# A hybrid decoder layer on eight cores: the last head pair, the causal mask and the order of the output units rearranged

**Profiler page.** One profiled execution on the slowest core, in us unless ns is written; L12 is line 12 of the kernel. 1 busy time (PEld: TensorE's weight loads), 2 busy tenths in 40 slices (PEclk: granted clock), 3 DMA queues, 4 the chain that ended last, 5 costly groups with the idle time before them and its releaser, 6 DMA issues.

```text
span 281.7 us, 3980 instructions; the slowest of 8 cores (280.7 to 281.7 us)
## 1 busy us (share of the span) xinstructions
PE 272.0 (97%) x1482; PEld 218.4 (78%) x1482; DVE 210.8 (75%) x263; ACT 193.7 (69%) x267; POOL 16.7 (6%) x39
## 2 busy tenths in 40 slices
PE   6999999999999999999999899999999999999994
PEld 6588868888888888888777648788888888887683
DVE  0769911999280109978897987999989999997896
ACT  2789302675610398986883879987888887879593
POOL 3000301000203000510000000000000000000000
PEclk9999999999999999999999999999999999999999
DMA  6899720022309999799999999999999999999202
GB/s 160 259 320 351 201 98 9 0 78 84 143 7 225 251 307 289 187 265 212 335 335 265 330 341 341 307 318 341 341 339 344 296 331 333 343 346 325 102 2 74
DMA packets 25283, 67.16 MB, mean 238 GB/s; under 512 B 2392, under 2 KB 7800, under 8 KB 25264
## 3 DMA queue, kind: packets, MB, share of 16 engines
q1 hardware_dynamic: 22928, 59.56, 65.5%
q0 software_dynamic: 2192, 7.08, 10.4%
q10 hardware_dynamic: 144, 0.26, 0.4%
HBM read 66.30 MB, written 0.56 MB: 237 GB/s over the span
## 4 chain that ended last, share of the span: by engine, by line
PE 84%; DVE 7%; ACT 4%; DMA 2%; issue 1%; ACTq 0%; DVEq 0%
PE ps L473 23%; PE ps L475 23%; PE ps L474 22%; DVE w_split L1236 3%; PE ps L675 3%; DMA head<-x_head 2%; PE ps L688 2%; ACT w_split L924 2%; PE ps L663 1%; PE ps L789 1%; PE ps L659 1%; PE ps L530 1%; PE ps L768 1%; PE ps L806 1%; PE ps L775 1%
## 5 line engine op out<-in xcount | busy, mean ns | idle before, releaser
L1236 DVE TENSOR_TENSOR w_split<-raw,w_split 128x1024 fp32r<-128x1024 f32 x31 | 37.3, 1221 | 21.9 <-ACT w_split L924 21.7
L1236 DVE TENSOR_TENSOR w_split<-raw_late,w_split 128x1024 fp32r<-128x1024 f32 x41 | 49.2, 1222 | 4.3 <-ACT w_split L924 3.4
L924 ACT ACTIVATE w_split<-raw_late 128x1024 fp32r<-128x1024 f32 x41 | 42.8, 1056 | 3.1 <-PE ps L475 3.0
L924 ACT ACTIVATE w_split<-raw 128x1024 fp32r<-128x1024 f32 x31 | 32.0, 1054 | 17.8 <-PE ps L475 17.7
L473 PE MATMUL ps<-w_split,h_t 128*128 128x512 f32 (+1 forms) x108 | 41.9, 388 | 0.0
L475 PE MATMUL ps<-w_split,h_t 128*128 128x512 f32 (+1 forms) x108 | 40.5, 375 | 0.0
L474 PE MATMUL ps<-w_split,h_t 128*128 128x512 f32 (+1 forms) x108 | 40.4, 374 | 0.0
L473 PE MATMUL ps<-w_split,xs 128*128 128x512 f32 x88 | 34.3, 390 | 0.0
L475 PE MATMUL ps<-w_split,xs 128*128 128x512 f32 x88 | 34.2, 389 | 0.0
L474 PE MATMUL ps<-w_split,xs 128*128 128x512 f32 x88 | 34.2, 389 | 0.0
L473 PE MATMUL ps<-xs,w_split 128*128 128x512 f32 x62 | 24.6, 397 | 0.0
(11 more groups left out here) (222 smaller groups left out, 484.8 us busy)
## 6 DMA issues: line engine op xcount, KB each, us to landing
raw_late<-weights SPq DMA_DIRECT2D x44, 512.0 KB, 17.4
raw<-weights SPq DMA_DIRECT2D x31, 512.0 KB, 15.8
raw_more<-weights SPq DMA_DIRECT2D x12, 512.0 KB, 18.2
raw_apart<-weights SPq DMA_DIRECT2D x8, 512.0 KB, 19.0
raw_late<-x_t SPq DMA_DIRECT2D x6, 512.0 KB, 12.7
raw_x<-weights SPq DMA_DIRECT2D x5, 512.0 KB, 16.8
bias<-c_scratch POOLq DMA_DIRECT2D x5, 512.0 KB, 12.6
raw<-weights SPq DMA_DIRECT2D x7, 256.0 KB, 12.7
```

What stands on the lines that cost most here:

```text
L924: ins = act.activation(as_slot(slot, w_split[SPLIT[n][0]][:, 0, :]), raw[slot], ACT.Copy)
L1236: ins = dve.tensor_tensor(as_slot(slot, w[:, 1, :]), raw[slot], as_slot(slot, w[:, 0, :].bitcast(fp32)), ALU.subtract)
```

**Timings so far.**

- time, median of 3 runs: 284.25 us (lowest 284.22)
- time of the profiled execution: 283.82 us
- its span (slowest core): 281.7 us
- span of the eight cores: 280.7 to 281.7 us
- TensorE busy: 272.0 us (97%)
- VectorE busy: 210.8 us (75%)
- ScalarE busy: 193.7 us (69%)
- GpSimd busy: 16.7 us (6%)
- share of TensorE in the chain that ended last: 84%

**Reference program.**

```python
z = rmsnorm(h, mix_pre_norm) @ w_in            # q, k, v, f_logit, g
log_f = log_sigmoid(f_logit + b_forget)
att = fox_attention(q, k, v, log_f)            # softmax(q k / 8 + c[t] - c[s], causal) v, 8 heads of 64
gm = chunked_spatial_gating(g, w_s, b_s, v_gain)
mixed = concat(rmsnorm(att, g_att), rmsnorm(gm, g_gm))
h = h + rmsnorm(mixed @ w_out, mix_post_norm)
a, b = split(rmsnorm(h, ffn_pre_norm) @ w_ffn_in)
h = h + rmsnorm((silu(a) * b) @ w_ffn_out, ffn_post_norm)
e = rmsnorm(p @ w_ple, ple_norm)
h = h + sigmoid(rmsnorm(h) @ w_ple_gate) * e
```

**Modification.**

- The additive causal mask was a TensorE product of the identity with `causal_bf` into the score bank. It is now added once to the last 128 columns of each head's bias row by GpSimd (`mask_row`), in rows 0 to 4 before the later bias rows are loaded, and in rows 5 to 7 after `gain_ffn_post` is requested. VectorE's `score` waits for that.
- The transposed probabilities of head 7 go to banks 0 and 1 in place of 4 and 5, and the output of the last pair to bank 4. ScalarE copies the second half of head 7, VectorE the others, in another order. The row sums are spread between the two halves of the last `attend`.
- ScalarE and VectorE split the units OUT_GM+3 and OUT_ATT at other places of their lists, and the attention gains are taken in two groups of pairs.
- At the gate, the square of h2 is taken before its last transposed rows are copied, the first half of the embedding is made before y2, and unit splits are placed anew.

```diff
         sem(n) for n in ("gain_mix_in", "gain_post_in", "gain_ffn_post_in", "gain_ple_in"))
     x_own_in = sem("x_own_in")
     wide_made = sem("wide_made")
+    masked = sem("masked")
     consts_made, ws_ready, wf_zeroed, wf_ready = (
         sem(n) for n in ("consts_made", "ws_ready", "wf_zeroed", "wf_ready"))
     act_step, dve_step = sem("act_step"), sem("dve_step")
...
 
     Y_BANKS = (7, 0)
 
-    LAST_ATT_BANK, SUMS_BANK, SQUARES_BANK = 1, 2, 3
+    LAST_ATT_BANK, SUMS_BANK, SQUARES_BANK = 4, 2, 3
+
+    def turned_bank(hd, half):
+
+        return half if hd == HEADS - 1 else 4 + half
     LAST = PAIRS - 1
 
     def att_at(pair):
...
                 src = c_scratch[hd:hd + 1, :].rearrange("o (k t) -> o k t", t=P)
                 pool.dma_start(bias[hd], src.partition_broadcast(P)).then_inc(bias_in[hd % 5], 16)
 
+            def mask_row(hd):
+                pool.wait_ge(bias_in[hd % 5], 16 * (hd // 5 + 1))
+                own = bias[hd][:, CHUNKS - 1, :]
+                pool.tensor_tensor(own, own, causal_bf[:, :], ALU.add).then_inc(masked, 1)
+
             for hd in range(HEADS):
                 if hd == 5:
+                    for row_in in range(hd):
+                        mask_row(row_in)
                     pool.wait_ge(unit_used, V_DONE)
                     pool.wait_ge(split_made, AT["w", U_GU] + 1)
                 if hd >= 5:
...
             row(gain_mix, gains[G_MIX:G_MIX + 1, D_ATT:D_MODEL], gain_mix_in)
             pool.wait_ge(unit_used, U_GU + 4)
             row(gain_ffn_post, gains[G_FFN_POST:G_FFN_POST + 1, :], gain_ffn_post_in)
+            for hd in range(5, HEADS):
+                mask_row(hd)
             pool.wait_ge(scored, 3)
             row(gain_post, gains[G_POST:G_POST + 1, :], gain_post_in)
             pool.wait_ge(p_turned, 2 * HEADS)
...
                     bank = 2 * (hd % 2) + c
                     tok = slice(c * BANK, (c + 1) * BANK)
                     nc.tensor.matmul(ps[:, bank, :], q_high[:, hd, :], keys[hd][:, tok], start=True, stop=False)
-                    if c == 1:
-                        nc.tensor.matmul(ps[:, bank, BANK - P:BANK], ident_bf[:, :], causal_bf[:, :],
-                                         start=False, stop=False)
                     mm = nc.tensor.matmul(ps[:, bank, :], q_low[:, hd, :], keys[hd][:, tok], start=False, stop=True)
                 mm.then_inc(scores_done, 1)
 
...
                     if hd == 0:
 
                         pe.wait_ge(gu_out, 1)
+                    elif hd == HEADS - 1:
+
+                        pe.wait_ge(scored, HEADS - 1)
                     else:
                         pe.wait_ge((p_first_moved, p_second_moved)[half], hd)
                     for kb in range(4 * half, 4 * half + 4):
-                        mm = nc.tensor.transpose(ps[:, 4 + half, kb % 4 * P:(kb % 4 + 1) * P],
+                        mm = nc.tensor.transpose(ps[:, turned_bank(hd, half), kb % 4 * P:(kb % 4 + 1) * P],
                                                  probs[hd % 3][:, kb * P:(kb + 1) * P], ident[:, :])
                     mm.then_inc(p_turned, 1)
 
...
                 if hd % 2 == 1 and hd < HEADS - 1:
                     attend(hd // 2)
 
-            def turn_gm():
+            def sums_and_gm():
+                spread_sums()
                 pe.wait_ge(gm_ready, 1)
                 turn(gv, 7, gm_turned)
 
-            spread_sums()
-            attend(LAST, turn_gm)
+            attend(LAST, sums_and_gm)
             pe.wait_ge(gm_split, 1)
             mixed_out(U_OUT_GM, 0, 0, mixed_rows(1))
             sum_channels()
...
                     act.wait_ge(gm_made, 1)
                     mean_square("gm", gm[:, :], junk_gm[:, :], D_GM, gm_squared)
             root("gm", gm_squared, gm_rooted)
-            high_units(U_OUT_GM + 4)
+            act.wait_ge(p_turned, 2 * HEADS)
+            act.wait_ge(pv_done, LAST)
+            act.activation(probs_t[1][:, 4:8, :], ps[:, turned_bank(HEADS - 1, 1), :].rearrange("p (k t) -> p k t", k=4),
+                           ACT.Copy).then_inc(p_second_moved, 1)
             act.wait_ge(sums_spread, 1)
             act.activation(spread[:, :, :].rearrange("p k t -> p (k t)"), ps[:, SUMS_BANK, :], ACT.Copy
                            ).then_inc(spread_ready, 1)
...
             high_units(U_OUT_ATT + 1)
             act.wait_ge(att_summed, 1)
             act.activation(att_root[:, :], ps[:, SQUARES_BANK, 0:P], ACT.Sqrt, bias=eps[:, 0:1]).then_inc(att_rooted, 1)
+            high_units(U_OUT_ATT + 2)
             for n in range(2):
                 pairs = slice(2 * n, 2 * n + 2)
                 act.wait_ge(att_ready, 2 * n + 2)
...
             root("y2", y2_squared, y2_rooted, parts=y_part)
             high_units(U_GATE + 3)
             first_rows(h2_turned, H2_BANKS[0], h2_first_made, lambda k: 1.0)
+            act.wait_ge(h2_ready, 4)
+            mean_square("h2", y_gm[:, :], junk[1][:, :], D_MODEL, h2_squared)
             for q in range(1, 4):
+                if q == 2:
+                    root("h2", h2_squared, h2_rooted)
                 act.wait_ge(h2_turned, q + 1)
                 act.activation(h_t[:, 0, 2 * q:2 * q + 2, :], ps[:, H2_BANKS[q], 0:2 * P].rearrange("p (k t) -> p k t", k=2),
                                ACT.Copy).then_inc(h2_high, 2)
             high_units(U_GATE + 4)
             act.wait_ge(h2_first_made, 2)
             act.activation(h_t[:, 0, 0:2, :], h_first[:, :, :], ACT.Copy).then_inc(h2_high, 2)
-            high_units(U_GATE + 6)
-            mean_square("h2", y_gm[:, :], junk[1][:, :], D_MODEL, h2_squared)
-            root("h2", h2_squared, h2_rooted)
             high_units(UNITS)
 
             step(act.activation(stat["e"][0], eps[:, 0:1], ACT.Sigmoid))
...
 
             def score(hd):
 
-                dve.wait_ge(bias_in[hd % 5], 16 * (hd // 5 + 1))
+                dve.wait_ge(masked, hd + 1)
                 if hd >= 3:
                     dve.wait_ge(p_turned, 2 * (hd - 2))
                 dve.wait_ge(scores_done, hd + 1)
...
             def move_first(hd):
                 dve.wait_ge(p_turned, 2 * hd + 1)
                 dve.wait_ge(pv_done, hd // 2)
-                dve.tensor_copy(probs_t[hd % 2][:, 0:4, :], ps[:, 4, :].rearrange("p (k t) -> p k t", k=4)
+                dve.tensor_copy(probs_t[hd % 2][:, 0:4, :], ps[:, turned_bank(hd, 0), :].rearrange("p (k t) -> p k t", k=4)
                                 ).then_inc(p_first_moved, 1)
 
             score(0)
...
                     dve.wait_ge(gu_out, 1)
                     dve.tensor_tensor(gm[:, :], gm[:, :], gu[:, :], ALU.mult).then_inc(gm_made, 1)
                 low_units(U_OUT_GM + pair)
-            for hd in (HEADS - 2, HEADS - 1):
-                move_first(hd)
-                move_second(hd)
-                if hd == HEADS - 2:
-                    dve.wait_ge(exped, HEADS)
-                    dve.reciprocal(row_inv[:, :], row_sum[:, :]).then_inc(sums_inverted, 1)
+            move_first(HEADS - 2)
+            move_first(HEADS - 1)
+            dve.wait_ge(exped, HEADS)
+            dve.reciprocal(row_inv[:, :], row_sum[:, :]).then_inc(sums_inverted, 1)
+            move_second(HEADS - 2)
 
 
             dve.wait_ge(gm_rooted, 1)
...
             dve.wait_ge(spread_ready, 1)
             for first, last in ((0, LAST), (LAST, PAIRS)):
                 if first == LAST:
-                    low_units(U_OUT_GM + 3)
                     dve.wait_ge(gm_high, 1)
                     dve.tensor_tensor(mix_t[1][:, 1, :, :], ps[:, 7, :].rearrange("p (k t) -> p k t", k=4),
                                       mix_t[1][:, 0, :, :].bitcast(fp32), ALU.subtract).then_inc(gm_split, 1)
                 dve.wait_ge(pv_done, last)
                 dve.tensor_tensor(att[:, first:last, :], ps[:, LAST_ATT_BANK if first == LAST else 6, first * P:last * P]
                                   .rearrange("p (k t) -> p k t", t=P), spread[:, first:last, :], ALU.mult).then_inc(att_made, 1)
-            low_units(U_OUT_ATT + 1)
+            low_units(U_OUT_GM + 4)
             dve.wait_ge(att_rooted, 1)
             step(dve.reciprocal(att_rstd[:, :], att_root[:, :]))
-            for pair in range(PAIRS):
-                dve.scalar_tensor_tensor(out=att_gained[:, pair, :], in0=att[:, pair, :], scalar=att_gain(pair),
-                                         in1=att_rstd[:, :], op0=ALU.mult, op1=ALU.mult).then_inc(att_ready, 1)
+
+            def gain_pairs(first, last):
+                for pair in range(first, last):
+                    dve.scalar_tensor_tensor(out=att_gained[:, pair, :], in0=att[:, pair, :], scalar=att_gain(pair),
+                                             in1=att_rstd[:, :], op0=ALU.mult, op1=ALU.mult).then_inc(att_ready, 1)
+
+            gain_pairs(0, 2)
+            low_units(U_OUT_ATT + 1)
             for n in range(2):
                 pairs = slice(2 * n, 2 * n + 2)
+                if n == 1:
```

(15 more changed lines are left out.)

**Forecast.** TensorE was taken to set the pace, with short waits between. Mask 0.6, last pair 0.4 and gate 0 summed to 1.0 us off 284.25, so 283.2 us was predicted, range 282.0 to 284.5 us.

**After the run.** Faster: a run takes 0.52% less time than it did.

The changed kernel takes 282.79 us (median of 4 runs, 282.27 to 282.88) against 284.4 us for the kernel before beside it (284.25 without an execution at 305.9 us, in which cores had a lower clock). The ratio is 0.9948, 95% interval 0.9934 to 0.9961, and leaves that execution out. In a second comparison it took 282.76 us against 283.99 us, ratio 0.9962 (0.9946 to 0.9977). So it is 0.4 to 0.5% faster.

A forecast was written before the change was run, and what follows sets the result against it.

The forecast's parts named there:

- The mask: Score stage: the mask product between two score products costs 0.07 us, eight times, 0.6 us, all on the chain.
- gm_t: Last pair: the sequence to gm_t loses a 1.13 us weight split ahead of it, so gm_t is ready about 0.5 us sooner.
- The new order of units: Last pair: two gains and a split (0.6 and 1.2 us) precede att_t's second half; 0.4 us kept in all, not 1.7.
- The gate: Gate stage: embedding half 0 (0.75 us) leaves VectorE's full queue, against two delays; counted 0, plus or minus 0.5 us.
- The delay of the second half of y_both: Gate stage: the weight split between the halves of y_both delays the second by about 0.4 us.
- The further delay from the h2 square: Gate stage: the h2 square (1.04 us) now precedes the rows, costing 0.3 to 0.4 us more.
- TensorE is the limit in the stage between: Stage between last pair and gate: TensorE sets the pace, so the earlier gain should pass through; no separate size given.

**Why the prediction was right, and which of its terms were not.**

The forecast was a kernel 1.0 us faster, at 283.2 us; measured were 282.79 us in one comparison (0.52% below the kernel before beside it) and 282.76 in another (0.38%). The stages named here are cut at instructions that all kernels have (first transpose of probabilities, VectorE's subtraction for gm_t, weight load of the first embedding product, first square of y2, first rows of y_gm, last y), and each is the median of the eight cores.

**The main cause is the way from the scores to the end of the output projection, which is 1.59 us shorter on every core** (24.02 + 13.57 us before, 23.09 + 12.91 after); the gate takes 0.24 us of that back, and 0.02 us is lost between. By parts: the mask 0.50 us (alone on GpSimd, the first stage took 23.52 us), the last pair's banks and copies with the weight split moved behind gm_t 0.43 us (alone, with the old order of units, 23.59 us), and the order of the output units 0.66 us (with it undone, 13.56 us instead of 12.90). The sum of the stages, 1.33 us, reaches the time of the whole change: the medians of the two comparisons are 1.5 and 1.2 us apart (one execution at 305.9 us left out).

- *The mask, said to cost 0.07 us in each of eight heads, 0.6 us.* The sum came out near, its working did not, and that is luck. From the first head's first score product to the second head's it took 1.05 us before and 0.93 with the mask on GpSimd, so the price is 0.12 us: the 0.07 ahead of the next product, and about 0.06 behind it, which was left out. Against that, nothing was kept between heads 1 and 2, and 0.14 us were lost between heads 6 and 7. From the first score product to gm_t's subtraction, the mask alone saved 0.62 us on 10 of 16 cores (two traces) and about 0.43 on the other 6; 0.50 us of it lie in the first stage, which has six of the eight heads. GpSimd's additions took 0.42 to 0.49 us each and were done in time: five of them between 95.7 and 104.7 us, the last at 128.72 us, for a row that VectorE first read at 141.09 us.
- *gm_t, said to be 0.5 us sooner because a weight split of 1.13 us no longer stands ahead of it.* Near: 0.43 us in the stage. But the split was not the larger part. Before, ScalarE's rounding of gm_t ended 23.84 us after the first transposes and VectorE's subtraction began at 24.02, so the split held it back by about 0.15 us. With the last pair alone the rounding ended at 23.55 us and the subtraction began at 23.58. The other 0.29 us are ScalarE's, which came sooner with the new banks and copies; the last transposes of probabilities ended 0.69 us sooner. No run parts the two.
- *The new order of units, said to cost part of the last pair's gain so that 0.4 us stay in all.* This is the step that failed: the term was mis-sized, and in sign too for this half. The last pair kept 1.09 us. The order does put two gains and a split ahead of the second half of att_t, as said. What the prediction missed is when this sequence starts. Before, the reciprocal for att_rstd stood behind a weight split and began at 153.76 us, though the root it needs was ready at 152.84:

```profile
152.49 0.35 ACT L1075 ACTIVATE att_root<-ps,eps 128x128 f32<-128x128 f32 x1
152.61 1.23 DVE L1236 TENSOR_TENSOR w_split<-raw_more,w_split 128x1024 fp32r<-128x1024 f32 x1 [1.52 <-ACT w_split L924]
153.76 0.95 DVE L1440 RECIPROCAL att_rstd<-att_root 128x128 f32<-128x128 f32 x1
```

  After, that split stands behind it, the root came at 151.72 + 0.35 us, and the reciprocal began at 152.10:

```profile
152.10 0.95 DVE L1457 RECIPROCAL att_rstd<-att_root 128x128 f32<-128x128 f32 x1 [0.34 <-ACT att_root L1092]
153.09 0.61 DVE L1461 SCALAR_TENSOR_TENSOR att_gained<-att,head,att_rstd 128x128 f32<-128x128 f32 x2
153.62 1.22 DVE L1255 TENSOR_TENSOR w_split<-raw_more,w_split 128x1024 fp32r<-128x1024 f32 x1
...
155.62 1.22 DVE L1255 TENSOR_TENSOR w_split<-raw_apart,w_split 128x1024 fp32r<-128x1024 f32 x1
156.75 0.42 DVE L1472 TENSOR_TENSOR att_t<-att_gained,att_t 128x256 fp32r<-128x256 f32 x1
```

  That is 1.66 us ahead, 0.76 of which come from the stage before (gm_t's products began at 149.06 instead of 149.82 us). It pays for the two items in front, and the split for the second att_t unit ends before att_t is ready, where before it began only at 157.31 and TensorE waited 0.71 us for it. The last pair with the old order of units, run beside the last pair with the new one, shows the same: the reciprocal began 0.92 us after its root instead of 0.03, and the wait of 0.71 us was back.
- *The gate, said to be 0 plus or minus 0.5.* 0.24 us slower. The delay of the second half of y_both, said to be 0.4 us, was 0.48; with this one split put back ahead of both halves it was gone, and the kernel took 282.35 us, less than the whole change's 282.76. The further delay from the h2 square, said to be 0.3 to 0.4 us, is there: TensorE's first product with h_t came 3.26 us after the first transposes of y_gm instead of 2.98. It does not reach the end. The last such product came only 0.09 us later, and from y_gm to the last y the stage is 0.24 us shorter with both the square ahead and the embedding away. These two weren't tried apart. At the very end the chain no longer runs through VectorE's queue but through TensorE's products. They fill it from 266.46 to 276.20 us, where before it followed VectorE from 268.81 us on.
- *"TensorE is the limit in the stage between, so the gain should pass through."* Right in both traces of each of the two kernels (97.78 to 97.82 us at the median), but not everywhere. With the last pair alone, on another chip, one core took 99.51 us there and its ScalarE waited for weights. This chance of failure was not named. The stage uses about 68 units of 512 KB in 97.8 us, 365 GB/s, and the page of the changed kernel has 306 to 353 GB/s in those slices, so the lead of the weights shrinks over the stage. By the Trainium skill, "HBM Reference", section Specifications (TRN2), two cores of a pair that both stream get about 358 GB/s each; the trace agrees, with a mean of 331 GB/s over the stage and all its slices below that.

What stays open is why the slowest core loses what the typical core gains. The last pair alone gave ratios of 1.0011 twice, on two chips, against about 0.9975 by its stages (1.09 us less 0.35 or so in y2). Its middle span over all cores and executions was 0.55 and 0.65 us below that of the kernel before, so most of the gain is real there; it is missing in the slowest of the eight cores, which sets the time. The traces show two things that can make a core the slowest. Weights landed late on 3 cores and on 1 with the last pair alone. And with the mask alone, the slowest core had lost its time at the start, with a granted clock of 0.67 of full from 9 to 12 us after a wait for x_head, and none in the feed-forward part. Only one execution of each has a trace, so how much either takes is argued, not shown.

Nor is it shown that coming sooner to the feed-forward stage brings the waits on, though the traces lean that way. On 24 cores of kernels that come there as late as the kernel before (two traces of it and one with the gate alone), every unit landed 1.05 us or more ahead of its split. With the mask or the last pair changed, it was less than 1 us on 20 of 64 cores. No trace of the kernel before was taken on the chips that had the waits; the gate alone ran on one of them and had none.

**What to carry to other kernels.**

Here one engine was 97% busy, and what was left lay in a few waits of half a microsecond at hand-overs and in eight small products. Price a new order by when its sequence starts, not only by what stands in it: an instruction whose operand was ready 0.9 us ago is the place to look. A filler such as a weight split belongs where its engine waits anyway; here that was ahead of the two halves of y_both and not between them, worth 0.47 us. And compare stages cut at common instructions, core by core; a part worth 0.5 us was plain there on every core, while the times of 12 executions told it from nothing on one chip and not on the other. The middle span over all cores and executions showed it on both.

**What was not expected of the hardware.**

The stages are the same within 0.1 us on all cores, wherever no core waits for weights, while whole times of the kernel before ran from 283.8 to 286.8 us on one chip. In the traces the cores differ at the start (first product at 6.7 to 9.2 us of the span, and 116.0 to 118.0 us from there to the first transposes) and by weights that land late; no run measured how much of the scatter of the times each makes up.

With the last pair alone, VectorE began the second half of y_both 0.49 us after the last thing that the profile shows it to need, where the kernel before took 0.11 us. ScalarE's second sum ended at 260.17 us on core 1, and this row follows:

```profile
260.66 0.69 DVE L1549 TENSOR_TENSOR y_both<-ps,gain_ffn_post 128x512 f32<-128x512 f32 x1 [0.60 <-ACT junk L1163]
```

This was so in all three traces with the last pair and without the gate's change (3.50 to 3.52 us at the median), and in none of the others with the split ahead of y_both (3.14 to 3.16 us). On the four cores of these three traces that had waited longest for weights the stage took 3.25 to 3.29 us. No run here explains it.
